# Reordering the end of an expert pass: output copies, one more high part ahead, and the transposes of the last block

**Trace summary.** The page is one execution under the profiler, slowest core; times in us unless marked ns, Lnnn a source line. Parts: engine busy times, 40 slices in busy tenths (PEclk is TensorE's granted clock), DMA queues, the critical chain, the costliest instruction groups (busy, mean ns, idle before and its releaser), DMA issues.

```text
span 2036.0 us, 34765 instructions
## 1 busy us (share of the span) xinstructions
PE 1891.6 (93%) x13744; PEld 1487.2 (73%) x13744; DVE 1337.0 (66%) x1530; ACT 1111.8 (55%) x1368; POOL 264.3 (13%) x223
## 2 busy tenths in 40 slices
PE   7899999899987989999779999999999999999993
PEld 6767664489977766664468888887888878788882
DVE  6533431355557523421279999999999999999996
ACT  4552112044424542112058887888888887888882
POOL 4603221120004503311110000000000000000001
PEclk9999999989998999999889999999999999999996
DMA  7520205693432321116659999999999999999972
GB/s 280 184 83 8 80 3 201 263 372 145 183 152 92 145 83 44 44 38 252 249 216 377 358 391 375 373 375 377 378 357 393 370 377 376 369 383 358 392 288 72
DMA packets 43923, 501.75 MB, mean 246 GB/s; under 512 B 5224, under 2 KB 5768, under 8 KB 15264
## 3 DMA queue, kind: packets, MB, share of 16 engines
q1 hardware_dynamic: 34512, 467.91, 59.5%
q0 software_dynamic: 9296, 32.20, 4.5%
HBM read 479.64 MB, written 20.45 MB: 246 GB/s over the span
## 4 chain that ended last, share of the span: by engine, by line
PE 85%; DVE 6%; issue 3%; ACT 3%; DMA 2%; POOL 1%; SPq 0%; ACTq 0%; DVEq 0%; POOLq 0%; another core or an unknown queue 0%
PE ps L922 83%; DVE M L1804 2%; PE ps L1453 1%; DVE M L1801 1%; ACT M L1498 1%; DVE lo_ring L1801 1%; ACT w_hi L1498 1%; DMA ring<-in_w_in 1%; DVE h L1804 1%; DVE M L1807 1%; DVE lnst L2054 0%; POOL lnst L788 0%; ACT L1498 0%; PE ps L1111 0%; DMA M<-in_router_w 0%
## 5 line engine op out<-in xcount | busy, mean ns | idle before, releaser
L1801 DVE TENSOR_TENSOR lo_ring<-ring,w_hi 128x1024 fp32r<-128x1024 f32 x387 | 460.5, 1222 | 37.7 <-ACT w_hi L1498 17.6
L1498 ACT ACTIVATE w_hi<-ring 128x1024 fp32r<-128x1024 f32 x387 | 401.1, 1058 | 63.3 <-PE ps L922 63.2
L1801 DVE TENSOR_TENSOR lo_extra<-M,w_hi 128x1024 fp32r<-128x1024 f32 x288 | 347.2, 1223 | 26.7 <-ACT w_hi L1498 6.6
L922 PE MATMUL ps<-w_hi,xgh 128*128 128x512 f32 x896 | 355.6, 397 | 5.7 <-DVE lo_ring L1801 5.7
L922 PE MATMUL ps<-w_hi,xgl 128*128 128x512 f32 x896 | 349.8, 390 | 0.0
L1498 ACT ACTIVATE w_hi<-M 128x1024 fp32r<-128x1024 f32 x288 | 302.7, 1060 | 57.6 <-PE ps L922 57.6
L1498 ACT ACTIVATE M<-ps 128x512 f32<-128x512 f32 (+2 forms) x258 | 136.5, 539 | 332.3 <-PE ps L922 248.6
L922 PEld LDWEIGHTS ps<-M 64*64 64x64 f32 (+3 forms) x5458 | 179.6, 138 | 74.6 <-issue 63.8
L1801 DVE TENSOR_TENSOR M<-M,ps 128x512 f32<-128x512 f32 (+1 forms) x176 | 108.5, 621 | 182.3 <-PE ps L922 149.7
L922 PE MATMUL ps<-M 64*64 64x64 f32 (+3 forms) x5458 | 211.8, 231 | 14.2 <-ACT M L1498 8.7
L922 PE MATMUL ps<-lo_ring,xgh 128*128 128x512 f32 x576 | 224.6, 390 | 0.0
(11 more groups left out here) (190 smaller groups left out, 2862.6 us busy)
## 6 DMA issues: line engine op xcount, KB each, us to landing
ring<-in_moe_wg SPq DMA_DIRECT2D x41, 2048.0 KB, 9.5
ring<-in_moe_wu SPq DMA_DIRECT2D x32, 2048.0 KB, 9.5
M<-in_moe_wd SPq DMA_DIRECT2D x32, 2048.0 KB, 9.4
M<-in_moe_wu SPq DMA_DIRECT2D x24, 2048.0 KB, 9.7
ring<-in_moe_wd SPq DMA_DIRECT2D x24, 2048.0 KB, 9.5
ring<-in_w_in SPq DMA_DIRECT2D x22, 2048.0 KB, 8.3
M<-in_moe_wg SPq DMA_DIRECT2D x16, 2048.0 KB, 9.1
ring<-in_ffn_w SPq DMA_DIRECT2D x9, 2048.0 KB, 10.4
```

The source lines that it names most:

```text
L922: return t.matmul(o, a, b, start=start, stop=stop, skip_group_check=shared)
L1498: return nc.scalar.activation(o, i, func, **kw)
L1801: return v.tensor_tensor(o, a, b, op)
```

**Timings so far.**

- time, median of three runs: 2036.17 us (2031.32 to 2036.54)
- the profiled execution: 2037.63 us, span 2036.0 us
- mean granted TensorE clock: 0.969
- busy, of the span: TensorE 93%, VectorE 66%, ScalarE 55%, GpSimd 13%
- VectorE's eight output copies: 0.68 us each, the first at 1161.5 us, the last at 2003.2 us
- from 1162 to 1287 us, a pass and a little: TensorE busy 123.59 of 125.00 us
- TensorE in the chain that ended last: 85% of the span

**Computes.**

```python
def swiglu(x, w_gate, w_up, w_down):
    return (jax.nn.silu(x @ w_gate) * (x @ w_up)) @ w_down

def moe_swiglu(x, router_w, wg, wu, wd):
    logits = (x @ router_w).astype(f32)
    top_logit, top_idx = lax.top_k(logits, TOP_K)          # TOP_K = 2
    top_p = jax.nn.softmax(top_logit, axis=-1)
    combine = jnp.sum(jax.nn.one_hot(top_idx, N_EXPERTS, dtype=f32) * top_p[..., None], axis=-2)
    out = jnp.zeros(x.shape, f32)
    for e in range(N_EXPERTS):                             # hidden width 3584
        out = out + combine[..., e:e + 1] * swiglu(x, wg[e], wu[e], wd[e]).astype(f32)
    return out.astype(x.dtype)
```

**Modification.** Four edits. One more high part and low part of the next pass (four, as there are buffers, where there were three) is made ahead of the output copy. ScalarE makes both halves of the output copy, where VectorE made the second. On TensorE the first two parts of the down product of block 5 come before the transposes of block 6, and the other two after them. The evictions of those transposes (`turned_a`) stand one part later in the programs of ScalarE and VectorE.

```diff
-        AHEAD = HI_BUFS - 1
+        AHEAD = HI_BUFS
...
-                if n == (last_part[f"g{b + 1}"] if b < NFB - 1 else last_part[f"u{b}"] + 1) + lead:
+                if n == (last_part[f"g{b + 1}"] if b < NFB - 1 else last_part[f"u{b}"] + 2) + lead:
                     turned_a(b)
...
                             pool.wait_ge(ya_ev, p + 2)
-                            pool.wait_ge(yd_ev, p + 2)
                             pool.sem_inc(pass_go, 1)
...
+                    pool.wait_ge(part_lo, total * SUBS + AHEAD)
                     pool.wait_ge(y_out, total * 16 + 16)
...
-                            def down(b):
+                            def down(b, parts=range(PARTS)):
                                 pe.wait_ge(atl_ev, p * NFB + (b + 1))
-                                for s in range(PARTS):
+                                for s in parts:
...
                                         pe.wait_ge(ya_ev, p + 1)
-                                        pe.wait_ge(yd_ev, p + 1)
...
                             last.then_inc(xg_mm, 1)
+                            down(NFB - 2, range(2))
                             turn_a(NFB - 1)
-                            down(NFB - 2)
+                            down(NFB - 2, range(2, PARTS))
                             down(NFB - 1)
...
                             act.wait_ge(part_mm, p * SUBS + 2 * SUBS)
                             act.wait_ge(y_out, p * 16 + 16)
-                            f(y[0:CAP, 0:512], ps[4][0:CAP, :]).then_inc(ya_ev, 1)
+                            for dh in range(2):
+                                last = f(y[0:CAP, dh * 512:dh * 512 + 512], ps[4 + dh][0:CAP, :])
+                            last.then_inc(ya_ev, 1)
...
-                    dve.sem_inc(yd_ev, 1)
...
-                            dve.wait_ge(part_mm, p * SUBS + 2 * SUBS)
-                            dve.wait_ge(y_out, p * 16 + 16)
-                            v.tensor_copy(y[0:CAP, 512:1024], ps[5][0:CAP, :]).then_inc(yd_ev, 1)
```

More of the change, by code:

```diff
@@ L553, in build @@
         dath_ev, datl_ev = lsem("dath_ev"), lsem("datl_ev")
-        ya_ev, yd_ev = lsem("ya_ev"), lsem("yd_ev")
+        ya_ev = lsem("ya_ev")
         pass_go, rows_at = lsem("pass_go"), lsem("rows_at")
```

**After the run.** About level: a run takes 0.29% less time than it did.

The changed kernel takes 2029.73 us (median of 20 runs), the kernel before 2036.26 us in the 20 runs beside it. The ratio is 0.9971 with a 95% interval of 0.9964 to 0.9979; times 2036.26 us that is 5.9 us less, between 4.3 and 7.3 (the two medians lie 6.5 us apart; this ratio, and those further down, are not quotients of the medians). The difference is small but clear of its interval.

A forecast was written before the change was run, and what follows sets the result against it. The prediction took TensorE to bound the expert passes, busy all but about 1.4 us in the stretch of a pass. Its terms, -6.8 + 0.9 + 0.8 = -5.1 us, gave 2031.0 us, with a range of 2026.5 to 2035.5.

The forecast's parts named there:

- The wait of the last block's transposes goes: End of a pass: two down parts fill TensorE's wait for silu times up, about 0.85 us; eight passes, about -6.8 us.
- The two down parts have their halves by then, and the evictions one part later come in time: Last block: high and low halves are made before the gap; later evictions still precede block 6's down product; no separate size.
- The fourth part ahead closes the gap at the turn, but the gap moves one part on: Next pass's start: gap moves from fourth to fifth part, 0.6 us; about +0.1 us in each of seven turns, +0.9 us.
- VectorE's lost copy frees nothing that anyone waits for: Output copy: taking VectorE's copy away shortens no wait; no gain counted.
- At the very end the copy comes 0.8 us later: Last pass: nothing hides the output copy, which ends some 0.8 us later behind the extra part; +0.8 us.
- All three terms of the prediction: Whole kernel: last block's transposes -6.8 us, turns between passes +0.9 us, copy in the last pass +0.8 us.
- the two cases that it gave 0.40 and 0.54: Whole kernel's time: faster by over 0.3%, chance 0.40; within 0.3%, chance 0.54.

**Why the prediction was right, and what its terms measured.**

The prediction was 2031.0 us, or 5.1 us less, with a range of 2026.5 to 2035.5; the kernel took 2029.73 us, 5.9 us less by the ratio (4.3 to 7.3) and 6.5 by the medians. **The whole gain comes from TensorE's order at the last block**: two parts of the down product now stand between the token transposes and the transposes of the gated block, where TensorE's weight loads had waited 1.0 us in each of eight passes for VectorE to multiply silu by up. With that order alone (and the evictions of these transposes one part later) a pass took 119.33 us against 120.24 before and 119.30 with the full change, and the kernel 0.997 of its time (0.996 to 0.998). The other two edits, the fourth part ahead and the whole output copy on ScalarE, made without that order, left the pass at 120.23 us and the kernel at 0.9997 of its time (0.9985 to 1.0009).

- *The wait of the last block's transposes goes: -6.8 us.* Right. The wait is gone from the trace, and by the passes with that order alone the term is 8 x 0.91 = 7.3 us. TensorE's matmul row showed 0.77 us of idle time, the weight loads' row 1.00; the measured 0.91 lies between, as the estimate of 0.85 did.
- *The two down parts have their halves by then, and the evictions one part later come in time.* Right, and the place of the evictions is not free. With them one part earlier, where they had stood, ScalarE stood 1.16 us for the transposes and was late with the next high part; the pass took 119.76 us, so this one line of the diff holds 0.46 us a pass, half of the gain (0.9983 of the time before, 0.9973 to 0.9993, instead of 0.9971).
- *The fourth part ahead closes the gap at the turn, but the gap moves one part on: +0.1 us a turn, +0.9 us.* Right in the mechanism; the size was wrong, nothing rather than 0.9 us (and 0.1 us in seven turns is 0.7, not 0.9). Counted by starts, three matmuls in a row lie 1.04 us apart at the gap, 1284.49 to 1285.53 us before and 1286.56 to 1287.60 after, where they else take 0.45: 0.6 us both times. The prediction had the 0.6 us after, but took it as larger than the gap before. TensorE waited 0.32 us ahead of the fourth part before, and 0.32 us ahead of the fifth after. The part made ahead lets ScalarE come later by the time that TensorE takes for one part, 1.36 us (84 of them fill 114 of the 120 us). Against that ScalarE has one more high part (0.97 us, from its start at 1281.54 to the copies at 1282.51) and a second copy (1.07 us for two where one took 0.60), and starts 0.09 us sooner after TensorE's first matmul of the pass (0.19 us where it was 0.28): 0.97 + 0.47 - 0.09 = 1.35 us. The two cancel. The prediction had both pieces a little longer, 1.0 and 0.55 us, and not the 0.09. That ScalarE's chain sets this gap is shown by a run that gave the second half of the copy back to VectorE, between its third and fourth low part: the chain was 0.50 us shorter, the weight load's wait fell from 0.74 to 0.25 us, the pass to 118.80 us and the kernel to 0.9946 of its time before (0.9932 to 0.996).
- *VectorE's lost copy frees nothing that anyone waits for.* Right, by the same run: with the 0.68 us copy back on VectorE TensorE waits 0.25 us at the turn instead of 0.74, and the whole is faster.
- *At the very end the copy comes 0.8 us later.* Right in sign, 0.5 us in size: from the start of TensorE's last matmul in the passes to GpSimd's issue of the last rows it is 2.7 us before (2001.9 to 2004.6) and 3.2 us after (1996.9 to 2000.1).

By the traces the terms make -7.5 (eight passes of the full change, 0.94 us each) + 0.5 = -7.0 us, within what was timed (-7.3 to -4.3). The rest of the difference between 7.0 and the timed 5.9 is not resolved: times of one kernel spread over some 9 us, more than the effect. All three terms of the prediction were off to the same side, 1.9 us in sum, so that its 5.1 us came as near to the timed value as it did is in part luck. Nor does the time test its chances: 0.29% less lies on the border of the two cases that it gave 0.40 and 0.54.

The table load that stands in ScalarE's chain took 1.28 us in every trace. The Trainium skill ("ScalarE: Activation LUTs", What ACT_TABLE_LOAD costs) states about 1283 ns for the load, with which the trace agrees, and a drain of about 1380 ns on top, which these rows do not show: the load begins at 1283.60 us, 0.02 us after the copies, and the next high part starts at 1284.89 us, 0.01 us after the load. Here the measurement decides; by an estimate from the page's figure such a drain in the chain would have made the gap at the turn over a microsecond wider.

**What to carry to other kernels.**

Where an in-order engine waits for a short chain through other engines, put work whose inputs are ready between the two ends of the chain, and then move the programs of the other engines by the same amount; left in their old place they wait for the moved work and turn the gain into a new wait. Making one item more ahead of a stall pays only if what is put in front of the next item is shorter than the time that the consumer takes for one item: compare the two sums. Here they were 1.35 and 1.36 us, and the part ahead gained nothing; with 0.50 us less in front of it a pass fell by 0.50 us. When a copy can be split over two engines, look for the engine whose chain ends in the wait, not for the one that looks busier.

**What the runs showed of the hardware.**

The windows view of the changed kernel has, for 120 us each, the busy time of the engines with their instructions, the granted clock, the share of the DMA engines and what they moved:

```profile
1170.00:1290.00 120.00, 119.68 (x545) 98.60 (x544) 110.62 (x102) 99.17 (x105) 1.06 (x2) 1.00 0.98 378
1290.00:1410.00 120.00, 119.68 (x545) 98.61 (x544) 110.61 (x102) 98.90 (x106) 1.07 (x2) 1.00 0.98 379
```

And this is what the queue that loads the weights waits for, from 1150 to 1990 us:

```profile
SPq L678 <- PE ps L922: 723.8, 144, 6.4
```

All transfers together, the weights and the token rows, move 378 to 379 GB/s with the DMA engines 0.98 busy, and yet TensorE, not memory, sets the pass: no wait for a transfer shows in the passes, while the queue stands 723.8 of 840 us until TensorE is done with a slot, and a pass could still be cut to 118.80 us. The weights alone, 21 tiles of 2048 KB or 44.0 MB in a pass of 119.30 us, make 369 GB/s. The Trainium skill ("DMA: Bandwidth & Descriptors", Where 436 GB/s comes from) puts the limit of memory for one core at about 358 GB/s, half of what two cores share; the same page has 425 GB/s for a core that streams with its neighbour idle. By an estimate from the 358 GB/s a pass would take at least 123 us and no reordering of TensorE could have gained; the measured rate is above it, and the measurement decides.

The starts of the passes differ from trace to trace (the first matmul of the expert layer at 1038.5 to 1043.2 us in six traces) though the work ahead of them is the same. The length of a pass agrees within 0.06 us in each trace, while single times of the kernel before spread over 8.6 us in 20 runs: a change of 6 us in 2036 is seen in the passes of one trace, and in the time only over many runs.
